# Gate/up weights of an expert in two slots of 4 MB instead of four slots of 2 MB

### What is the reference?

```python
def _clamped_swiglu(h):
    x_glu = jnp.minimum(h[..., ::2], SWIGLU_LIMIT)
    x_lin = jnp.clip(h[..., 1::2], -SWIGLU_LIMIT, SWIGLU_LIMIT)
    return x_glu * jax.nn.sigmoid(SWIGLU_ALPHA * x_glu) * (x_lin + 1.0)

    def expert_block(args):                       # inside _moe
        xb, e = args
        h = xb @ w_gate_up[e] + b_gate_up[e]      # (rows, 1024) @ (1024, 2048)
        return _clamped_swiglu(h) @ w_down[e] + b_down[e]    # (rows, 1024) @ (1024, 1024)
```

### What was edited?

The gate/up ring becomes two slots of four rows. Each load moves 4 MB, 32 KB for each partition in one piece. The waits follow from the constants: TensorE waits for a landing before rows 0 and 4 (before: 0, 2, 4 and 6), and the sync engine reloads after rows 3 and 7 (before: after 1, 3, 5 and 7). The loads of the first two experts stay at 1 MB, one for each row. The copy that writes `x_tok` permutes the features for four rows to a slot. The bytes, the memory and the matmuls stay the same.

```diff
-GU_SLOTS = 4
+GU_SLOTS = 2
 GU_ROWS = KT // GU_SLOTS
...
             half = x_tok[u // 2][0:MT, (u % 2) * HALF:(u % 2 + 1) * HALF]
-            A(half.rearrange("p (s i f) -> p s f i", i=GU_ROWS, f=P),
-              pb[XB[u]][0:MT, :].rearrange("p (s f i) -> p s f i", i=GU_ROWS, f=P), ACT.Copy,
+            A(half.rearrange("p (i f) -> p f i", i=GU_ROWS),
+              pb[XB[u]][0:MT, :].rearrange("p (f i) -> p f i", i=GU_ROWS), ACT.Copy,
               scale=rt[0:MT, u // 2:u // 2 + 1]).then_inc(S("xtok_ready"), 1)
```

### Where does the old version spend its time?

One profiled execution on the slowest core, in us unless ns is written; L12 is line 12 of the kernel. 1 busy time (PEld: TensorE's weight loads), 2 busy tenths in 40 slices (PEclk: granted clock), 3 DMA queues, 4 the chain that ended last, 5 costly groups with the idle time before them and its releaser, 6 DMA issues.

```text
span 1124.5 us, 16551 instructions
## 1 busy us (share of the span) xinstructions
PE 997.3 (89%) x6588; PEld 423.9 (38%) x6588; DVE 397.3 (35%) x898; ACT 205.3 (18%) x441; POOL 7.0 (1%) x7
## 2 busy tenths in 40 slices
PE   6987999999998899889997999789789879979975
PEld 5765875333332333332332333233233323323322
DVE  6978646222322232221322132223333333222223
ACT  4576333111110111110110011011111111101110
POOL 1000000000000000000000000000000000000000
PEclk9978999999999999989999999999989999989998
DMA  9513871999999999999999999999999999999995
GB/s 360 174 45 102 336 310 55 367 425 428 412 421 426 426 428 427 426 427 427 414 428 425 427 417 428 427 427 428 427 428 428 426 428 427 427 427 427 427 427 217
DMA packets 39149, 426.27 MB, mean 379 GB/s; under 512 B 7045, under 2 KB 10245, under 8 KB 12705
## 3 DMA queue, kind: packets, MB, share of 16 engines
q1 hardware_dynamic: 37296, 422.87, 89.9%
q10 hardware_dynamic: 1728, 2.11, 0.5%
q0 software_dynamic: 48, 0.15, 0.0%
HBM read 419.86 MB, written 2.51 MB: 376 GB/s over the span
## 4 chain that ended last, share of the span: by engine, by line
PE 58%; DMA 32%; DVE 4%; ACT 3%; issue 1%; ACTq 1%; SPq 0%; DVEq 0%
PE banks L520 55%; DMA gu_ring<-w_gu_dram 32%; PE banks L906 1%; PE banks L862 1%; DVE raw L1886 1%; ACT x_tok L1315 1%; ACT s_p L1227 1%; PE banks L913 0%; PE banks L656 0%; ACT gath L1326 0%; ACT raw_s L1370 0%; DVE hl L1898 0%; DVE hT L1903 0%; PE banks L960 0%; PE banks L967 0%
## 5 line engine op out<-in xcount | busy, mean ns | idle before, releaser
L1932 DVE TENSOR_TENSOR xT<-xT,banks 128x576 f32<-128x576 f32 x132 | 94.1, 751 | 545.3 <-PE banks L520 545.3
L520 PE MATMUL banks<-gu_ring,xe 128*64 128x512 f32 x1152 | 269.8, 606 | 10.4 <-DMA gu_ring<-w_gu_dram 10.0
L520 PE MATMUL banks<-gu_ring,xe_s 128*32 128x512 f32 x1152 | 156.3, 642 | 46.3 <-DMA gu_ring<-w_gu_dram 36.3
L520 PEld LDWEIGHTS banks<-gu_ring,xe 128*64 128x64 f32 x1152 | 76.0, 138 | 166.1 <-issue 142.3
L520 PE MATMUL banks<-dn_ring,hT 128*64 128x512 f32 x576 | 129.3, 597 | 4.9 <-DVE hT L1903 4.9
L520 PEld LDWEIGHTS banks<-gu_ring,xe_s 128*32 128x32 f32 x1152 | 29.3, 112 | 137.4 <-issue 85.0
L520 PE MATMUL banks<-dn_ring,hT_s 128*32 128x256 f32 x1152 | 69.0, 387 | 5.2 <-ACT xe_s L1360 3.2
L520 PEld LDWEIGHTS banks<-dn_ring,hT 128*64 128x64 f32 x576 | 39.2, 137 | 79.4 <-issue 73.0
L1341 ACT ACTIVATE raw<-banks 128x512 f32<-128x512 f32 x18 | 10.8, 597 | 228.3 <-PE banks L520 228.3
L520 PE MATMUL banks<-x_tok,oh 96*64 96x512 f32 x216 | 51.6, 613 | 0.0
L520 PEld LDWEIGHTS banks<-dn_ring,hT_s 128*32 128x32 f32 x1152 | 35.4, 111 | 38.7 <-issue 16.1
(11 more groups left out here) (347 smaller groups left out, 861.6 us busy)
## 6 DMA issues: line engine op xcount, KB each, us to landing
gu_ring<-w_gu_dram SPq DMA_DIRECT2D x120, 2048.0 KB, 24.2
dn_ring<-w_dn_dram SPq DMA_DIRECT2D x64, 2048.0 KB, 21.2
gu_ring<-w_gu_dram SPq DMA_DIRECT2D x16, 1024.0 KB, 8.9
w_out<-w_out_dram SPq DMA_DIRECT2D x2, 2048.0 KB, 9.9
w_in<-w_in_dram SPq DMA_DIRECT2D x3, 1024.0 KB, 16.2
w_in<-w_in_dram SPq DMA_DIRECT2D x4, 512.0 KB, 10.4
W<-W1c SPq DMA_DIRECT2D x16, 128.0 KB, 2.3
w_glu<-w_glu_dram SPq DMA_DIRECT2D x1, 2048.0 KB, 8.5
```

Of the source, the lines that this page charges most:

```text
L520: return nc.tensor.matmul(out, lhsT, rhs, start=start, stop=stop, **kw)
L1932: X.tensor_tensor(two, two, pair[(1, 3)[n % 2]].rearrange("p (h f) -> p h f", h=2)[:, :, 0:T], ALU.add).then_inc(S("acc_done"), 1)
```

### How long did it take before?

| | before |
|---|---|
| time, median of 3 runs | 1129.37 us (1128.41 to 1130.03) |
| profiled execution, its own time | 1126.78 us |
| its span | 1124.5 us |
| TensorE matmul (PE) busy | 997.3 us, 89% |
| HBM read / written | 419.86 MB / 2.51 MB |
| mean DMA rate over the span | 379 GB/s |
| gate/up loads of 2 MB: number, median from issue to landing | 120, 24.2 us |
| down loads of 2 MB: number, median from issue to landing | 64, 21.2 us |

### Faster or slower?

Run time went up by 0.81%.

| | before | changed |
|---|---|---|
| time, median of 9 runs each | 1128.12 us (1126.16 to 1130.03) | 1137.09 us (1132.24 to 1140.78) |
| ratio | | 1.0081, 95% interval 1.0068 to 1.0095 |
| profiled execution, its own time / span | 1126.78 / 1124.5 us | 1140.78 / 1138.5 us |
| gate/up loads: number, KB each, median issue to landing | 120, 2048, 24.2 us | 60, 4096, 20.5 us |
| down loads, median issue to landing | 21.2 us | 18.0 us |

The changed kernel is 9 us slower. A load of twice the size now lands sooner after its issue: it finds less work ahead of it in the queue.

The account below looks back on a forecast made before the run. The prediction took the transfer of expert weights as the bound, 29.5 us for each expert. It summed 6.4 us over three rounds, about 1 us at the stage's start and 1 us at its end to +8 us: 1137 us, range 1130 to 1148.

Parts of the forecast that it names:

- where the wait arises: 32-slot expert before the large one: rows 4 and 5, 1.07 us each, also wait for the last landing; TensorE leaves 2.1 us later.
- the down projection of the large expert holds up the queue: 64+32-slot expert: the next loads wait for its down projection, reached 2.1 us later, so the queue stays dry 2.1 us longer.
- the 2.1 us of the prediction: Large expert's down projection: TensorE reaches it 2.1 us later and the queue stays dry that much longer in each affected round.
- the forecast of 6.4 us for three rounds: Expert stage: the 2.1 us longer dry spell in three of four rounds, the first having no such wait; 6.4 us.
- the later reload is bridged by the queue: Around 512.6 us the queue holds about 11 us of work; the first half is issued about 6 us later, so it survives.
- The piece size: Gate/up loads: 8 KB pieces ran at 423 GB/s, as fast as 16 KB ones, so 32 KB pieces were given nothing.
- its case for a faster kernel: TensorE slack in late experts hides the dry spell; longer pieces move 0.5% faster, saving 3 us: 1126 us; faster 0.10.
- The start and the end of the stage: Expert stage: about 1 us at the start, where the second load comes as the queue empties, and 1 us at its end.

### Why the total was right and its main step was not

**The main cause.** With slots of 4 MB the 64+32-slot expert, of which there is one in each round of four, cannot start until its whole first half has landed. Between the last landing of the expert ahead of it and that moment the DMA engines move two transfers of 4 MB, the down weights and the half, 19.5 us in the trace. TensorE needs 15.9 us to come there, so it stands for 3.6 us. (All figures are of the third such expert; the four wait 2.9, 2.5, 3.6 and 3.6 us.) With 2 MB slots only 6 MB had to land first, 14.7 us at the 427 GB/s of this stage, and TensorE, there after 15.7 us, had no wait. After the wait the granted clock is 0.50 (1.2 GHz), and two rows take 8.4 us, not 5.7 us. The down projection of this expert, which frees the slots for the next loads, is late by both, and the DMA engines, which set the pace of this stage, run out of work: the rate fell to 246 and then to 107 GB/s for 4 us each, where before it fell once, to 344 GB/s. That the wait is enough for the loss was shown by a kernel that kept all loads and reloads as before and only let row 0 of the four large experts wait for both 2 MB slots of the half: 1136.5 us against 1126.0 us, ratio 1.0078 (1.0058 to 1.0098), where the change measured 1.0081. Its waits there were longer than in the changed kernel, 5.1 to 5.6 us at three of the four, so its loss is not the exact share of this wait. With the half-wait everywhere but there it took 1129.3 us, ratio 1.0019 (1.0 to 1.0037), and with the half-wait everywhere 1134.0 us, ratio 1.0055 (1.0038 to 1.0071), less than the two parts alone would add up to.

**The total.** Predicted were 1137 us, a range of 1130 to 1148 us, and a slower kernel; measured were 1137.09 us. The number is close partly by luck: the wait arises in another expert than forecast, has another size, and costs clock that the sum did not hold.

**The step that failed: where the wait arises.** The prediction placed the added delay in the 32-slot expert ahead of the large one: rows 4 and 5 wait for the same landing as rows 6 and 7, TensorE leaves 2.1 us later, and those 2.1 us reach the end of the large expert. They did not. From that landing to the large expert's first row 15.7 us passed before the change, 15.9 us in the changed kernel up to the point where TensorE is free for that row, and 15.8 us in the kernel with late waits everywhere but in the large expert's first half. The two extra rows were really behind the landing, but the old wait of 3.0 us had left the clock at half, so that the matmuls behind it that combine the expert before took 2.3 us and the last row 1.6 us. With the wait cut to 0.5 us the clock stayed at full speed, and they took 1.2 and 1.1 us. This is the round of the third large expert; in the round of the second the old wait was only 0.9 us and the clock had not fallen. (The prediction also says once that TensorE waited for a slot two experts before the large one; the wait it reads is in the expert directly before.) The prediction counted the work moved behind the landing and not the clock that the shorter wait gave back, and it never set the landing of the large expert's own first half against the moment at which TensorE gets there.

**The mechanism that was right: the down projection of the large expert holds up the queue.** The prediction had the loads behind it come later and the DMA queue stay dry for longer. Relative to the loads ahead of the large expert they came 4.6, 3.7, 6.3 and 5.3 us later in the four rounds, and behind the third the rate was down to 107 GB/s for 4 us. So the 2.1 us of the prediction were too small for this step by a factor of 1.7 to 3. Less of it came through to the length of a round, 6.9, 1.7 and 2.1 us, a mean of 3.5 us, in a profiled execution 3.7 us longer than the median one. Part of the delay is taken back in the rest of the round, and the forecast of 6.4 us for three rounds stands against 10.6 us in this trace.

**The claim that the later reload is bridged by the queue: nearly right.** With both 2 MB loads of a half held back until its last row was used, and all else as before, the kernel took 1128.4 us against 1126.9 us, ratio 1.0016 (1.0004 to 1.0028), 2 us where nothing was forecast in the rounds. In the changed kernel the wait and the late reload come together, and a second low point of the queue appears behind the third large expert's gate/up rows (246 GB/s), which at that expert neither the kernel with late reloads alone nor those with the late start alone show. The late start in all experts (0.55%) and the late reload (0.16%) sum to 0.7%, and 0.8% was measured, a difference within the intervals.

**The share of the clock.** With eleven small matmuls put into the large expert's wait the granted clock stayed at 1.00, the two rows took 5.7 us, and the changed kernel fell to 1131.8 us, ratio 1.0036 (1.0022 to 1.005) against 1.0081. Somewhat over half of the loss is the clock. The Trainium skill, page "TensorE: Matmul & The Clock Gate", section "HAM oscillation — how this bites in real kernels", describes this pattern: waits for DMA between bursts of matmuls throttle the array, and the next burst starts slow. The trace of the changed kernel agrees, with 3.6 us of waiting and rows at 1.2 GHz behind it. It is not so each time: after 3.8 us of waiting at the third large expert of the kernel with 16 KB pieces the clock stayed at 2.4 GHz.

**The piece size: a faster rate, no effect in time that could be told.** The prediction gave 32 KB pieces nothing, and its case for a faster kernel gave them 0.5%. In the late experts, where the DMA engines are always busy, the changed kernel moves 430 GB/s and the one before 427 to 428 GB/s. With the 4 MB load issued as two loads with 16 KB pieces, and all else as in the changed kernel, the rate there was 427 GB/s, so the gain is that of the pieces. By our estimate it is worth about 2 us over the 380 us of these experts. The time with 16 KB pieces was 1137.2 us, ratio 1.0085 (1.0057 to 1.0113), the same within the interval. The prediction's own row had a hint of it: it called 8 KB pieces at 423 GB/s as fast as 16 KB ones at 427 GB/s, and the 0.9% between them is more than the 0.5% of its other case. The Trainium skill, page "DMA: Bandwidth & Descriptors", section "Where 436 GB/s comes from", puts the ceiling of the SBUF ports at 435.2 GB/s, which leaves little above the measured rate. For loads from HBM the same section expects the HBM side to bind at about 358 GB/s; the 430 GB/s measured here, with one core at work, is above that, and the measurement decides.

**The start and the end of the stage.** The prediction allowed 1 us for each. Behind the first large expert the lag is 5.3 us. Of these, 0.7 us were there ahead of that expert, and 4.6 us are again its own first wait of 2.9 us and the slow rows behind it, in a round for which the prediction had nothing but this 1 us. With the half-wait but early reloads that expert waited only 0.2 us, so here the later reload has a part in the wait. At the end the lag grows by 1.3 us behind the last gate/up landing of the expert before the last.

### What carries over to other kernels?

When the granularity of a ring is changed, set for each consumer, and above all for the longest one, the moment at which it comes to its first slot against the moment at which the whole slot has landed. Count both from the last landing ahead of it: the queue needs the bytes that stand ahead, the slot itself included, over the measured rate (8 MB at 430 GB/s, 19.5 us), and TensorE needs the time of the work that lies between (15.9 us). A full DMA queue hides later reloads well (0.16% here) and hides a later start badly (0.55%). A wait of TensorE costs its length and in most cases slow rows behind it, so a wait that is made shorter somewhere else can give time back in the same sum.

### What did the runs show of the hardware?

The clock that falls after a short wait is nearly as dear as the wait: 3.6 us of idle TensorE were followed by rows that took 2.7 us more at the third large expert and 1.6 us more at the fourth. After a wait of 3.0 us in the kernel before, two groups of matmuls behind it took 3.9 us, where at full clock they take 2.3 us. The clock does not fall each time. In the changed kernel and the three others that wait long at the large experts' first row there are 13 such waits of 2.5 to 5.6 us; behind 11 of them row 0 ran slow, and behind two, of 3.2 and 3.8 us, it ran at full clock. With 1.0 us of idle time the clock stayed at 1.00. With 32 KB for each partition in one piece the busy DMA engines moved 430 GB/s, with 16 KB 427 GB/s.
